# Query and key norm of a delta rule: square sums, root and reciprocal by rows

### What does this kernel compute?

```python
def l2_normalize(x):
    return x * lax.rsqrt(jnp.sum(x * x, axis=-1, keepdims=True) + EPS)

def gated_deltanet(qkv, z, b, a, conv_w, a_log, dt_bias, norm_g):
...
    qkv = short_conv(qkv, conv_w).astype(jnp.float32)
...
    q = l2_normalize(q) * (GDN_DIM ** -0.5)
    k = l2_normalize(k)
...
```

### What does the change do?

The square sums become 8 products of 512 columns, each with an eight-column weight that has a one in one column, into one 8-row tile (bank 4). Root and reciprocal work on that tile of 8 rows by 512 tokens. ScalarE copies the rounded part, VectorE takes the rest, and each head is spread by two products on rounded parts, whose weight is one column of an 8 by 8 identity, broadcast. One semaphore of a later stage (`tok_ready`) is folded into another.

```diff
@@ ScalarE
+                    if n == 17:
+                        nc.scalar.activation(head_of[:], ident[0:2 * H, 0:2 * H], ACT.Copy)
                     if n == 18:
-                        norm_std(act, "qk", 2 * H, 1.0)
+                        act.wait_ge(S["ss_ready"], nth("qk") + 1)
+                        nc.scalar.activation(qk_rows[:], bank[4][0:2 * H, :], ACT.Sqrt,
+                                             bias=eps_col[0:2 * H]).then_inc(S["std_ready"], 1)
+                    if n == 20:
+                        act.wait_ge(S["rs_ready"], nth("qk") + 1)
+                        nc.scalar.activation(qk_hi[:], qk_rows[:], ACT.Copy).then_inc(S["qk_split"], 1)
@@ TensorE
-                norm_sums(pe, "qk", 2 * H, mixt)
+                for g in range(2 * H):
+                    pe.wait_ge(S["sq_ready"], sq_seen("qk") + g + 1)
+                    last = nc.tensor.matmul(bank[4][0:2 * H, :], consts[:, C_HOT + 7 - g:C_HOT + 15 - g], mixt[:, g, :],
+                                            start=g == 0, stop=g == 2 * H - 1)
+                last.then_inc(S["ss_ready"], 1)
                 for n in range(20, 24):
                     win_slab(n)
                 for n in range(24, 28):
-                    norm_spread(pe, "qk", 2 * H, range(2 * (n - 24), 2 * (n - 24) + 2))
+                    pe.wait_ge(S["qk_split"], 2)
+                    for g in (2 * (n - 24), 2 * (n - 24) + 1):
+                        if g >= 2:
+                            pe.wait_ge(S["norm_used"], used_seen("qk") + g - 1)
+                        one_head = head_of[:, g:g + 1].to_broadcast([2 * H, P])
+                        nc.tensor.matmul(bank[5 + g % 2][:], one_head, qk_hi[:], start=True, stop=False)
+                        nc.tensor.matmul(bank[5 + g % 2][:], one_head, qk_lo[:], start=False,
+                                         stop=True).then_inc(S["rstd_bc"], 1)
                     win_slab(n)
@@ VectorE
                     if n == 19:
-                        norm_rs(dve, "qk", 2 * H)
+                        dve.wait_ge(S["std_ready"], nth("qk") + 1)
+                        V.reciprocal(qk_rows[:], qk_rows[:]).then_inc(S["rs_ready"], 1)
+                    if n == 21:
+                        dve.wait_ge(S["qk_split"], 1)
+                        V.tensor_tensor(qk_lo[:], qk_rows[:], qk_hi[:].bitcast(F32), ALU.subtract).then_inc(S["qk_split"], 1)
@@ VectorE, in the expert mixer
-                V.tensor_tensor(w_tok, w_tok, g_tok[:], ALU.mult).then_inc(S["tok_ready"], 1)
-                dve.wait_ge(S["acc_zero"], 2)
-                dve.wait_ge(S["tok_ready"], 1)
+                V.tensor_tensor(w_tok, w_tok, g_tok[:], ALU.mult).then_inc(S["acc_zero"], 1)
+                dve.wait_ge(S["acc_zero"], 3)
```

More of the change, by code:

```diff
@@ L305, in trunk @@
         assert me[0] <= mp[0] - 3 * 2 * T * 4
+        mq = [mg[0] - 2 * T * 4]
+        qk_rows = place("qk_rows", [2 * H, T], F32, mq)
+        qk_hi = place("qk_hi", [2 * H, T], F32R, mq)
+        qk_lo = place("qk_lo", [2 * H, T], F32R, mq)
+        head_of = place("head_of", [2 * H, 2 * H], F32R, mq)
+        assert mq[0] <= m[0]
         rows_of = place("rows_of", [P, 2, P], I32, m)
@@ L354, in trunk @@
         names = """at_oc2 at_rec low_made intra_made low_dve tk_chain places_ready picks_ready small_loaded p_loaded slab_hi slab_lo slab_used
-            sq_ready sq_folded ss_ready std_ready rs_ready rstd_bc norm_used act_hi_ready act_lo_ready normed
+            sq_ready sq_folded ss_ready std_ready rs_ready qk_split rstd_bc norm_used act_hi_ready act_lo_ready normed
             win_evac z_made early_evac rstd_in_ready conv_acc conv_done conv_chain bat_ready bat_copied ba_ready wba_hi_ready wba_lo_ready
@@ L364, in trunk @@
             hot1_ready hot2_ready hot2_gap hot2_act_ready gm_ready gm_copied stored_a stored_b
-            xnat_ready xnat_copied rows_ready gath_used acc_zero tok_dots tok_gelu tok_ready acc_ready
+            xnat_ready xnat_copied rows_ready gath_used acc_zero tok_dots tok_gelu acc_ready
             e_scaled y_ready u_gelu w_ready w_hi_ready w_lo_ready v_added
```

### Where does the old version spend its time?

How to read it: one execution, slowest core, us unless ns; L and a number is a source line. 1 busy time by engine, 2 the same in 40 slices (tenths; PEclk the granted TensorE clock), 3 DMA queues, 4 the chain that set the end, 5 groups by cost and what they waited for, 6 DMA issues and landing times.

```text
span 3533.1 us, 59685 instructions
## 1 busy us (share of the span) xinstructions
PE 3450.6 (98%) x19944; PEld 3254.5 (92%) x19944; DVE 2779.7 (79%) x5688; ACT 1571.4 (44%) x2511; POOL 1151.3 (33%) x860
## 2 busy tenths in 40 slices
PE   8999999999999999999999899999999999999998
PEld 6877799999999999999988778999999989999997
DVE  7357588898997888888773666888889978888886
ACT  5344433336785333333443444333377753333333
POOL 0000012227775345444100000122177753554450
PEclk9999999999999999999999999999999999999999
DMA  4200244458999999999432002444589999999992
GB/s 148 80 19 1 68 140 145 144 166 289 345 336 358 344 368 388 377 381 380 163 102 78 7 1 78 147 150 148 173 320 337 343 356 355 379 380 376 386 365 95
DMA packets 266843, 814.19 MB, mean 230 GB/s; under 512 B 24880, under 2 KB 107056, under 8 KB 263088
## 3 DMA queue, kind: packets, MB, share of 16 engines
q1 hardware_dynamic: 93168, 339.06, 26.7%
q0 software_dynamic: 73728, 268.47, 20.7%
q10 hardware_dynamic: 99776, 204.50, 16.2%
HBM read 709.17 MB, written 102.76 MB: 230 GB/s over the span
## 4 chain that ended last, share of the span: by engine, by line
PE 89%; DVE 4%; DMA 3%; ACT 1%; issue 1%; POOL 0%; ACTq 0%; DVEq 0%; SPq 0%
PE bank L455 25%; PE bank L456 25%; PE bank L457 25%; PE bank L1509 5%; PE bank L1275 2%; DMA gath<-slabs,rows_of 1%; DMA gath<-u_rows,rows_of 1%; PE bank L514 1%; PE bank L490 1%; PE bank L1465 1%; PE bank L1376 1%; PE bank L1375 1%; DMA hidden_dram<-hst 1%; PE bank L1204 1%; PE bank L1187 0%
## 5 line engine op out<-in xcount | busy, mean ns | idle before, releaser
L452 DVE TENSOR_TENSOR wlo<-raw,whi 128x1024 fp32r<-128x1024 f32 x628 | 794.8, 1266 | 406.8 <-ACT whi L406 377.0
L455 PE MATMUL bank<-act_hi,whi 128*128 128x384 f32 (+1 forms) x2848 | 1010.3, 355 | 6.3 <-ACT hst L931 3.3
L456 PE MATMUL bank<-act_lo,whi 128*128 128x384 f32 (+1 forms) x2848 | 998.5, 351 | 0.0
L457 PE MATMUL bank<-act_hi,wlo 128*128 128x384 f32 (+1 forms) x2848 | 998.2, 351 | 0.0
L406 ACT ACTIVATE whi<-raw 128x1024 fp32r<-128x1024 f32 x628 | 665.9, 1061 | 722.5 <-PE bank L457 703.0
L455 PE MATMUL bank<-w_hi,whi 128*128 128x384 f32 x2048 | 685.5, 335 | 2.6 <-DVE w_lo L2161 2.6
L457 PE MATMUL bank<-w_hi,wlo 128*128 128x384 f32 x2048 | 684.1, 334 | 0.0
L456 PE MATMUL bank<-w_lo,whi 128*128 128x384 f32 x2048 | 684.1, 334 | 0.0
L622 POOL TENSOR_TENSOR onehot<-onehot,cidx 128x800 f32<-128x800 f32 x56 | 123.9, 2244 | 1443.1 <-DVEq L2035 1443.1
L455 PEld LDWEIGHTS bank<-act_hi,whi 128*128 128x128 f32 x2848 | 537.1, 189 | 39.0 <-ACT hst L931 3.6
L635 POOL DMA_INDIRECT gath<-slabs,rows_of x256 | 436.4, 1705 | 403.7 <-DVE acc L2196 355.7
(11 more groups left out here) (322 smaller groups left out, 3917.9 us busy)
## 6 DMA issues: line engine op xcount, KB each, us to landing
raw<-slabs SPq DMA_DIRECT2D x636, 512.0 KB, 4.8
hidden_dram<-hst ACTq DMA_DIRECT2D x256, 192.0 KB, 4.0
gates_dram<-stage ACTq DMA_DIRECT2D x24, 2048.0 KB, 7.5
h_sb<-hidden_dram ACTq DMA_DIRECT2D x64, 768.0 KB, 8.2
g_sb<-gates_dram ACTq DMA_DIRECT2D x32, 1536.0 KB, 18.8
gath<-u_rows,rows_of POOLq DMA_INDIRECT x256, 7.9
gath<-slabs,rows_of POOLq DMA_INDIRECT x256, 9.1
res<-x_t SPq DMA_DIRECT2D x2, 1024.0 KB, 7.1
```

What stands on the lines that cost most here:

```text
L452: nc.vector.tensor_tensor(wlo[k][:], raw[k][:], whi[k][:].bitcast(F32), ALU.subtract).then_inc(s_slab_lo, 1)
L455: nc.tensor.matmul(out, a_hi, b_hi, start=first, stop=False)
L456: nc.tensor.matmul(out, a_hi, b_lo, start=False, stop=False)
L457: return nc.tensor.matmul(out, a_lo, b_hi, start=False, stop=last)
```

### How long did it take before?

| | before |
|---|---|
| median of 3 runs | 3531.97 us (3530.44 to 3535.03) |
| the profiled execution's own time | 3535.0 us |
| its span | 3533.1 us |
| TensorE (PE) busy | 3450.6 us, 98% of the span |
| VectorE (DVE) busy | 2779.7 us, 79% |
| ScalarE (ACT) busy | 1571.4 us, 44% |
| GpSimd (POOL) busy | 1151.3 us, 33% |
| chain that ended last | PE 89%, DVE 4%, DMA 3% |

### Did it help?

The kernel needs nearly the same time, 0.46% less.

| | before | after |
|---|---|---|
| median of 13 runs | 3534.67 us (3527.38 to 3543.34) | 3519.35 us (3508.39 to 3524.97) |
| ratio, 95% interval | 1 | 0.9954 (0.9942 to 0.9965) |
| span of the profiled execution | 3533.1 us | 3509.4 us |
| first layer, transposes ahead of slab 16 to the copy of slab 27 | 85.8 us | 78.9 us |
| second layer, the same stretch | 87.4 us | 78.9 us |

The kernel is faster: the ratio is worth 16.3 us of 3534.67, with an interval of 12.4 to 20.5. The last two rows measure the stage that the change touches, from the start of the transposes of `ba_t` (113.9 and 114.1 us in the first layer) to the start of ScalarE's last copy into `davt`. The stage lost 6.8 and 8.4 us, 15.2 together, in one execution of each kernel; the medians differ by 15.3.

What follows compares the result with a forecast made beforehand. The prediction took TensorE to bound the input-projection stage. Sums (5.4 us) and spread (3.4 us) saved 8.8 us a layer, 17.6 us for two, giving 3514.5 us, with a range of 3508 to 3523 us.

Steps and rivals of the forecast that it cites:

- That TensorE bounds the stage and shrunken work is saved: Input-projection stage, slabs 19 to 27: waits run unbroken through TensorE, so what its work shrinks by is saved unless a new wait appears.
- Sums: Square sums on TensorE: 10.57 us become 7.0, saving 3.6 us, plus 1.8 if the clock stays up; 5.4 us a layer.
- Spread: Spreading the heads on TensorE: two heads fall from 1.78 to 0.92 us, and four pairs save 3.4 us a layer.
- The chain of the root behind slabs 20 to 23: New root, reciprocal, rounded part and rest on ScalarE and VectorE: done in about half of 23.3 us, off the path.
- The route to slower: Row chain takes 35 us instead of about 12; TensorE waits 12 us ahead of slab 24: 3538 us; chance of slower 0.03.
- Sum: Whole kernel: savings of 8.8 us a layer, 17.6 us for two layers, giving 3514.5 us.

### Why was the prediction right, and which step missed?

**Main cause.** The gain of 16.3 us (ratio 0.9954) is mostly TensorE's clock. Before, 32 products of a single column stood in one block; TensorE was busy all through it, and the granted clock fell from 1.00 to 0.50 about 3 us in (2.4 to 1.2 GHz), and stayed there into the next slab. With the change's 512-column products it stays at 1.00. With the old single-column products kept, but set one head at a time between and inside the slab products, the clock also stayed at 1.00, and the stage was 11.0 us shorter over the two layers; the change shortened it by 15.2. Of the other 4.2 us, 3.8 are the spread's. The whole execution of that kernel was 6.7 us faster (interval 2 to 11), so these are shares of the stage, and not of the whole time.

The Trainium skill, in "TensorE: Matmul & The Clock Gate", section "Why this matters for your kernels", asks for no idle gaps of TensorE between bursts of products, so that the clock stays up. Here the clock fell without such a gap: TensorE was shown busy 1.00 of 1.00 us in the windows before, at and behind the fall.

**That TensorE bounds the stage and shrunken work is saved: right.** No new wait appeared. The stage lost 15.2 us, and the median 15.3 (3534.67 to 3519.35 us).

**Sums, 5.4 us a layer: the amount held, the split did not.** The new sums took 6.96 us where 7.0 was forecast. From the start of the sums to the first spread it took 4.9 us less in the first layer and 6.5 less in the second. But the forecast gave 3.6 us of it to the shape of the products and 1.8 to the clock. It compared 10.57 us, measured largely at half clock, with a form timed at full clock. Set two heads at a time behind four slabs, at full clock, the old products took 6.8 us, no more than the new. The shape gave next to nothing. The old block's own trace says the same: at the 0.112 us from record to record that it had before the fall, its 64 records would take 7.1 us (an estimate). The half clock then cost 3.4 and 4.4 us inside the blocks of 10.57 and 11.58 us, and 1.5 and 2.1 us in the slow slab products behind them: 4.9 and 6.5 a layer, which is what was saved. That the forecast amount held says nothing for its cause, since 10.57 less 7.0 is the same whatever made the block long.

**Spread, 3.4 us a layer: the step that missed.** The forecast priced the four products of two heads at the slab products' 0.23 us each, 0.92 us. That is the step in a stream of equal products; it left out what a change of weight shape costs. The spread's weights have 8 rows, the slabs' 128, and each switch cost 0.2 us: 0.39 us for two heads, 1.6 us a layer. From the first spread to the end of slab 27 it took 29.1 us before and 27.2 after, so 1.9 us were left of 3.4. With the weights and the tile padded to full size the same products stepped 0.23 us, and the stretch fell to 25.6 us, where the forecast had wanted it. The Trainium skill, in "TensorEngine Tiling (Array Packing)", section "Key Properties", says that changing the tiling mode drains TensorE. The 0.2 us for a switch would fit that, but no run here shows that 8-row weights are another mode.

**The chain of the root behind slabs 20 to 23: right.** It was forecast to fit, in about half of the 23.3 us of those slabs. The reciprocal of 512 elements a row took 3.33 us, the rest was ready 11.3 us after the sums, and 10.7 us were left before the spread. The route to slower, a wait ahead of slab 24, did not open.

**Sum: 17.6 us forecast, 3514.5 us.** 15.2 us were found in the stage: 3 of what the spread was given were lost to the switches, and the sums gave 0.6 more than forecast, as the clock had cost more in the second layer. The 3519.35 us also belong to a set of runs in which the kernel before stood at 3534.67 us instead of 3531.97. That the time fell inside the range with one step missed owes something to the range's width.

### What carries over to other kernels?

Before pricing a shorter form by its rows, look at the granted clock in which each row was measured: a block of single-column products can look slow only because the clock falls in it, and then the cure may be to break it up or to lengthen its products, whichever is easier. How small the pieces must be has to be tried: one head at a time held the clock here, two at a time did not. Price small products between large ones with the switch of weight shape on either side, or pad them to the neighbours' shape when the padding costs no more columns. (Here it shortened the stages by 3.6 us in all, too little to see in whole executions.) A gain of a tenth of a per cent is read from a stage in the trace; the time of a whole execution varies by more than that with where the clock falls elsewhere.

### What did the runs show of the hardware that was not expected?

- The clock fell in a block in which TensorE was shown without a gap. A single-column record came every 0.112 us at 1.00 and every 0.213 at 0.50. It fell in all four such blocks of the two kernels profiled with one, 2.3 to 4.8 us from the start, and in neither layer of the two with 512-column sums.
- Cut into groups of 16 records (1.70 us each), the block still let the clock fall once a layer, behind the group that follows two 16-column gate products; cut into groups of 8 (about 0.8 us) it did not. Whether the gate products had a part in it was not tried.
- A product with 8-row weights between products with 128-row weights cost 0.2 us at each change of shape, though its weight load was no longer than theirs (180 to 184 ns against about 190).
- The reciprocal of an 8 by 512 tile took 3.33 us on VectorE, the subtraction of the same size 0.67 us.
